# Weight rows in HBM grouped by eight partitions for all units, instead of unit by unit

## What was changed

The host lays each of the four weight tensors out as [16 groups][units][8 rows][2176] instead of [units][128 rows][2176]. The eight rows of partitions 8g to 8g+7 of one unit still lie together (69,632 bytes), and behind them come the same eight rows of the next unit. The source of a unit's DMA is then 16 pieces of eight rows, 36, 16, 88 or 44 times 69,632 bytes apart. The number of DMAs, their order, waits, destinations, row length and bytes are as before.

```diff
         def unit_src(n):
-            if n < U_OUT:
-                return t["w_in"][n, :, 0:UNIT]
-            if n < U_FF:
-                return t["w_out"][n - U_OUT, :, 0:UNIT]
-            if n < U_DOWN:
-                return t["w_ff"][n - U_FF, :, 0:UNIT]
-            return t["w_down"][n - U_DOWN, :, 0:UNIT]
+            for name, first, end in (("w_in", U_KV, U_OUT), ("w_out", U_OUT, U_FF), ("w_ff", U_FF, U_DOWN),
+                                     ("w_down", U_DOWN, U_END)):
+                if n < end:
+                    return t[name][:, n - first, :, 0:UNIT]
...
                 if n in FINE:
                     for k in range(UK):
-                        sp.dma_start(raw[:, n % RAW, k_part(k)], unit_src(n)[:, k_part(k)]).then_inc(s.part_in[n][k], 16)
+                        sp.dma_start(raw[:, n % RAW, k_part(k)], unit_src(n)[:, :, k_part(k)]
+                                     ).then_inc(s.part_in[n][k], 16)
...
+def by_eights(w):
+
+    return np.ascontiguousarray(w.reshape(-1, P // 8, 8, ROW).transpose(1, 0, 2, 3))
...
-    shared = {"w_in": w_in, "w_out": w_out, "w_ff": w_ff, "w_down": w_down, "par": np.ascontiguousarray(par),
+    shared = {"w_in": by_eights(w_in), "w_out": by_eights(w_out), "w_ff": by_eights(w_ff),
+              "w_down": by_eights(w_down), "par": np.ascontiguousarray(par),
```

## The computation

```python
hn = rms_norm(hp, norm1_g[l])
bg, cg, xc, q, k, v = project(hn, w_in[l])          # hn @ w_in, (2048, 4608)
u = cg * xc
cy = short_conv(jnp.pad(u, ((0, 0), (CONV_W - 1, 0), (0, 0))), conv_w[l])
q = rope(q, pos_p)
k = rope(k, pos_p)
ao = attn_prompt(q, k, v, attn_sinks[l])            # sliding window of 128, sinks
hp = hp + merge_groups(bg, cy, ao, conv_norm_g[l], attn_norm_g[l], w_out[l])   # (2048, 2048)
hp = hp + swiglu(rms_norm(hp, norm2_g[l]), w_gate[l], w_up[l], w_down[l])      # 2 x (2048, 5632), (5632, 2048)
...                                                  # the same for the sample tokens, with their caches
y_prompt = rms_norm(hp[:, N_META:], final_norm_g)
```

## Baseline

| what | before |
|---|---|
| time, median of 3 (lowest to highest) | 598.99 us (598.48 to 600.26) |
| profiled execution: time / span of the slowest core | 599.27 us / 597.5 us |
| spans of the eight cores | 594.1 to 597.5 us |
| median span of die 0 / die 1, granted clock | 595.3 / 595.8 us, 0.984 / 0.983 |
| TensorE (matmul) busy | 561.9 us (94%) |
| VectorE busy | 479.5 us (80%) |
| ScalarE busy | 419.7 us (70%) |
| GpSimd busy | 28.8 us (5%) |
| HBM read | 195.08 MB, 328 GB/s (read and written) over the span |
| weight queue (q1) | 28,862 packets, 195.25 MB, 96.4% of 16 engines' span |

### Profiler output for the unedited kernel

One profiled execution on the slowest core, in us unless ns is written; L12 is line 12 of the kernel. 1 busy time (PEld: TensorE's weight loads), 2 busy tenths in 40 slices (PEclk: granted clock), 3 DMA queues, 4 the chain that ended last, 5 costly groups with the idle time before them and its releaser, 6 DMA issues.

```text
span 597.5 us, 8346 instructions; the slowest of 8 cores (594.1 to 597.5 us)
## 1 busy us (share of the span) xinstructions
PE 561.9 (94%) x2572; PEld 339.6 (57%) x2572; DVE 479.5 (80%) x431; ACT 419.7 (70%) x457; POOL 28.8 (5%) x32
## 2 busy tenths in 40 slices
PE   5899999999898999999899898998989999999995
PEld 3676666666555565665555554555545655555452
DVE  2669989879889788887878777778778878788785
ACT  3877669987868677776666665666657686577774
POOL 1001000508000000000000000000000000000000
PEclk9999999999989899999999998999989999999999
DMA  8999999999999999999999999999999999999992
GB/s 238 335 340 341 336 337 344 339 337 344 338 333 343 336 348 341 338 338 340 343 343 344 337 341 341 343 338 320 313 325 338 334 339 340 342 337 343 336 325 92
DMA packets 29526, 196.58 MB, mean 329 GB/s; under 512 B 3604, under 2 KB 4302, under 8 KB 6188
## 3 DMA queue, kind: packets, MB, share of 16 engines
q1 hardware_dynamic: 28862, 195.25, 96.4%
q10 hardware_dynamic: 366, 0.37, 0.3%
q0 software_dynamic: 256, 0.42, 0.2%
HBM read 195.08 MB, written 0.95 MB: 328 GB/s over the span
## 4 chain that ended last, share of the span: by engine, by line
DMA 65%; PE 25%; DVE 4%; issue 3%; ACT 2%; SPq 1%; DVEq 0%; ACTq 0%
DMA raw<-w_ff_in 41%; DMA raw<-w_down_in 22%; PE bank L441 8%; PE bank L442 8%; PE bank L450 7%; DMA raw<-w_in_in 2%; DVE w_lo L1024 2%; ACT w_hi L736 1%; PE bank L516 1%; PE bank L487 0%; DVE score L1130 0%; DVE stat L1136 0%; SPq L417 0%; PE bank L538 0%; DVE h L1161 0%
## 5 line engine op out<-in xcount | busy, mean ns | idle before, releaser
L1024 DVE TENSOR_TENSOR w_lo<-raw,w_hi 128x2048 fp32r<-128x2048 f32 (+2 forms) x279 | 426.6, 1565 | 94.9 <-ACT w_hi L736 93.4
L736 ACT ACTIVATE w_hi<-raw 128x2048 fp32r<-128x2048 f32 (+2 forms) x280 | 361.2, 1324 | 146.0 <-DMA raw<-w_ff_in 56.0
L441 PE MATMUL bank<-w_hi,hn_hi 128*67 128x512 f32 x352 | 140.6, 400 | 0.0
L442 PE MATMUL bank<-w_hi,hn_lo 128*67 128x512 f32 x352 | 140.2, 398 | 0.0
L450 PE MATMUL bank<-w_lo,hn_hi 128*67 128x512 f32 x352 | 96.5, 396 | 0.0
L441 PE MATMUL bank<-w_hi,f_hi 128*67 128x512 f32 x176 | 70.2, 399 | 1.0 <-ACT w_hi L736 0.8
L442 PE MATMUL bank<-w_hi,f_lo 128*67 128x512 f32 x176 | 69.1, 393 | 0.0
L450 PEld LDWEIGHTS bank<-w_lo,hn_hi 128*67 128x67 f32 x352 | 49.3, 140 | 34.2 <-issue 2.2
L442 PEld LDWEIGHTS bank<-w_hi,hn_lo 128*67 128x67 f32 x352 | 49.0, 139 | 32.3 <-issue 1.4
L441 PEld LDWEIGHTS bank<-w_hi,hn_hi 128*67 128x67 f32 x352 | 48.8, 139 | 32.4 <-issue 1.2
L441 PE MATMUL bank<-w_hi,x_hi 128*67 128x512 f32 (+1 forms) x160 | 64.8, 405 | 2.6 <-ACT w_hi L736 2.2
(11 more groups left out here) (169 smaller groups left out, 282.2 us busy)
## 6 DMA issues: line engine op xcount, KB each, us to landing
raw<-w_ff_in SPq DMA_DIRECT2D x88, 1024.0 KB, 12.2
raw<-w_down_in SPq DMA_DIRECT2D x42, 1024.0 KB, 9.2
raw<-w_in_in SPq DMA_DIRECT2D x35, 1024.0 KB, 12.6
raw<-w_out_in SPq DMA_DIRECT2D x16, 1024.0 KB, 12.4
raw<-w_down_in SPq DMA_DIRECT2D x8, 256.0 KB, 7.4
x_t<-x_t_in SPq DMA_DIRECT2D x1, 1170.0 KB, 10.7
raw<-w_in_in SPq DMA_DIRECT2D x4, 256.0 KB, 6.3
x_t<-x_t_in SPq DMA_DIRECT2D x1, 390.0 KB, 4.6
```

Source lines behind the costliest of these rows:

```text
L441: mm(out, a_hi[:, k0 + k, cols], w, start=first and k == 0, stop=False)
L442: mm(out, a_lo[:, k0 + k, cols], w, start=False, stop=False)
L736: act.activation(w_hi[:, n % SPLIT, cols], raw[:, n % RAW, cols], ACT.Copy).then_inc(s.hi_made, 1)
L1024: dve.tensor_tensor(w_lo[:, n % RAW, cols], raw[:, n % RAW, cols], w_hi[:, n % SPLIT, cols].bitcast(F32), ALU.subtract).then_inc(s.lo_made, 1)
```

## Timing with the edit

Run time went up by 35.2%.

The change makes the kernel 35% slower: 819.22 us (median of 7 runs, 802.48 to 847.7) against 598.99 us, ratio 1.3522 with a 95% interval of 1.3487 to 1.3557. Ratios here are taken over the executions outside the chip's slower state (808.52 and 812.34 us for this kernel), so they can differ a little from the ratio of two medians, 1.37 here. The profiled execution took 821.34 us; its slowest core, core 6, spans 819.6 us. The eight cores now lie far apart, where they were within 3.4 us of one another before. Columns: the core's span and its mean granted TensorE clock.

What follows compares the result with a forecast made beforehand. The prediction took the weight stream to bound the kernel nearly everywhere (566 us, the rest start and tail). It summed the change's effects to 0 us and added 1 us: 599 + 1 = 600 us, range 591.0 to 615.0 us.

Steps and rivals of the forecast that it cites:

- What bounds the kernel: Nearly everywhere the weight stream at 341 GB/s, 184 units in about 566 us; each 1% of rate worth about 5.7 us.
- The prediction's own sum: Whole kernel: 184 weight units at 3.08 us each, about 566 us, with the rest being the start and the tail.
- SyncE's cost: At SyncE, which issues the weight transfers: it mostly waits, so a slightly longer address pattern costs it nothing.
- the sum as 0 us: Weight stream: spacing in memory and sharing among 16 engines, both unpriced, taken as 0 us, plus 1 us toward slower.
- The strongest way to the other side: Sixteen streams meet in memory, whole run falls to 330 GB/s: 19 us more, 618 us; slower by over 0.3%: 0.36.
- Its premise: In memory, for the 618 us case: the sixteen streams lie a multiple of 32 KB apart.

## Afterwards

### Why the prediction was wrong

The forecast was 600 us, with a range of 591 to 615 us. The kernel took 819.22 us.

**What bounds the kernel.** The prediction said that the weight stream bounds it nearly everywhere and that each 1% of its rate is worth about 5.7 us. That holds for a slower stream. After the change 95% of the chain that ended last is DMA, and between 200 and 300 us the stream moved 245 GB/s where it had moved 341. The prediction's own sum with this rate gives 566 us x 341 / 245 + 33 us = 821 us (an estimate), and the slowest core spans 819.6 us. For a faster one it can hold for about 3% at most: PE was 25% of the chain before, and with half of the weights left out the kernel still took 584.43 us against 601.02 us beside it (one run each).

**SyncE's cost.** It said that a longer address pattern costs SyncE nothing, as it mostly waits. Right: its waits for landings grew, from 213.8 to 325.2 us for w_ff, so it still had time to spare.

**The failed step: "the sum as 0 us".** The prediction saw that a source of 16 pieces may be shared out among the 16 DMA engines in another way, so that engines write into the same entry of SBUF at one time. It gave this no price, because no row had one, and added 1 us. The term measured 220 us (819.22 - 598.99). "I see no row that prices either" was no ground for zero, because the packet times in the trace of the kernel before give a bound. A lone packet of 8,192 bytes takes 309 ns, and two taking turns take 618 ns. If all 16 engines pair up, the rate is 8 x 8,192 bytes / 309 ns = 212 GB/s (an estimate), and 184 units of 1,048,576 bytes need 910 us. So the range needed an upper end of that size, or the chance of slower had to be far higher.

**The strongest way to the other side.** It named the right side, slower, but the wrong place: streams meeting in memory, 618 us. With every row far apart in HBM and a plain source of 128 rows the kernel took 620.66 us against 613.48 us beside it, ratio 1.0130 (1.0016 to 1.0244). Its time is near the 618 us only because this chip ran the kernel before at 613.48 us. Far spacing is a small cost at most, and the change's 35% does not come from it. Its premise was also off for two of the four tensors: 36 and 44 times 69,632 bytes (w_in and w_down) are multiples of 16 KB, not of 32 KB.

**The main cause.** It is the form of the source: 16 pieces of eight rows in place of one run of 128 rows. With the 16 pieces left close together and the units one after another, so that only the form changed, the kernel took 835.52 us against 613.48 us beside it, ratio 1.3561 (1.3382 to 1.3741), the whole loss. The same packets then take longer: 529 ns in the median after the change and 309 ns before, with the DMA engines full in both.

**Why the packets take longer, as far as it is shown.** Their time depends on which partitions are written together. Half units written to partitions 0 to 63 took 598 ns per packet in the median, and half units of the same form written to partitions 32 to 95 took 309 ns, both at 185 GB/s. Loading each unit in plain transfers of partitions 0 to 63 and 64 to 127, with HBM as before, took 829.84 and 844.4 us, like the change; as many transfers cut by columns took 636.04 us. The Trainium skill has the map behind this in SBUF — State Buffer, Door 1: bits 2 to 4 and bit 6 of a partition's number pick one of 16 entries, so partitions 0 to 63 reach 8 of them and 32 to 95 all 16. The packet times of those two runs agree with it.

**What is argued and not shown.** No row names the DMA engine of a packet, so which partitions an engine got is not seen. That each engine now gets eight neighbouring partitions, and that engines four apart then share entries, fits: packets of up to twice 309 ns, rates 7 to 25% above 212 GB/s, and stretches of up to 349 GB/s on a core whose engines were perhaps out of step. The Trainium skill's DMA: Bandwidth & Descriptors, in "The descriptor swizzle", has a plain 128-partition transfer give each engine two groups of four partitions, 32 apart, on one entry. The 309 ns of most packets before the change agree with that. The two half loads also read different rows of each unit in HBM, and no run kept the rows and moved the destination alone. Open too: units loaded as partitions 32 to 95, 0 to 31 and 96 to 127 were expected at 650 to 780 us and took 818.36 and 851.09 us, no better than with cuts at 64 and 96, and their mean packet was slower, 535 against 506 ns. The count of entries that each transfer reaches doesn't explain that.

### What to carry to other kernels

In a kernel bound by its loads, keep the outermost dimension of both sides of a full-width DMA at the 128 partitions; a layout that makes the source 16 pieces of eight rows cost 35% here with the same bytes and packets. If a load must cover fewer partitions, choose them so that all entries are reached (32 to 95 rather than 0 to 63: the DMA engines were busy 56% instead of 81% for the same 185 GB/s), with no other kind in flight beside it, as the mixed transfers here gained nothing. When the rate falls with the engines still full, look at the time of single packets first: a median that moves from its old value (309 ns) towards the double of it (529 to 598 ns here) suggests packets that take turns.

### What the runs showed of the hardware

- The loss isn't steady: slices of one core (core 2, its last slice aside) ran at 220 to 349 GB/s, and the cores' spans were 710.1 to 819.6 us, against 594.1 to 597.5 us before. In the seven executions after the change the slowest core was 46 to 134 us behind the fastest.
- TensorE's granted clock was lower with the slower stream: 1.00 (2.4 GHz) between 200 and 300 us before and 0.90 after, a mean of stretches at 2.4 GHz and at 1.2 GHz, while PE was busy 98.37 and 74.52 us of the 100. Over the whole span the mean was 0.984 on core 1 before and 0.941 on core 6 after. It is not what sets the end here: PE is 1% of the chain.
- With only partitions 32 to 95 of each unit loaded from unit 10 on, about half of the weight bytes, the kernel still took 584.43 us against 601.02 us beside it (one run each), and the chain was 81% PE. So less loading could save the kernel before about 3% until TensorE bounds it, which a DMA share near 1.00 doesn't tell.
